# RMS norms handed on by rounded values, last squares summed on TensorE, and products of constants in TensorE's waits

**Profile.** The page is one execution under the profiler, slowest core; times in us unless marked ns, Lnnn a source line. Parts: engine busy times, 40 slices in busy tenths (PEclk is TensorE's granted clock), DMA queues, the critical chain, the costliest instruction groups (busy, mean ns, idle before and its releaser), DMA issues. The chain is left out here.

```text
span 3075.6 us, 38790 instructions
## 1 busy us (share of the span) xinstructions
PE 2896.1 (94%) x16100; PEld 2445.9 (80%) x16100; DVE 1446.9 (47%) x1607; ACT 1105.1 (36%) x1511; POOL 85.7 (3%) x92
## 2 busy tenths in 40 slices
PE   8898999999999899999898968899999999899999
PEld 7788999998986678888676767688887787678887
DVE  5664333233424544445466745544545765543322
ACT  5443332222232224332354434433223336444321
POOL 0000000002200000000000010000002000000000
PEclk9899999999999999999999989999999999899999
DMA  4212332323221135556322221355555221033322
GB/s 128 66 42 69 95 93 75 93 83 103 68 82 56 55 84 158 154 153 191 106 82 69 69 42 42 107 152 162 166 170 114 82 96 32 14 96 95 91 85 84
DMA packets 409375, 292.65 MB, mean 95 GB/s; under 512 B 24851, under 2 KB 388180, under 8 KB 409250
## 3 DMA queue, kind: packets, MB, share of 16 engines
q1 hardware_dynamic: 403210, 286.68, 32.1%
q0 software_dynamic: 1600, 3.55, 0.8%
q10 hardware_dynamic: 4440, 0.64, 0.2%
HBM read 286.16 MB, written 4.13 MB: 94 GB/s over the span
## 5 line engine op out<-in xcount | busy, mean ns | idle before, releaser
L197 DVE TENSOR_TENSOR w_lo<-w_raw,w_hi 128x2048 fp32r<-128x2048 f32 (+3 forms) x237 | 498.8, 2104 | 525.3 <-ACT w_hi L191 524.8
L191 ACT ACTIVATE w_hi<-w_raw 128x2048 fp32r<-128x2048 f32 (+3 forms) x237 | 416.1, 1756 | 259.0 <-PE ps L272 151.7
L270 PE MATMUL ps<-ffn_h_hi,w_hi 128*128 128x264 f32 (+1 forms) x1056 | 341.3, 323 | 6.6 <-DVE ffn_h_lo L380 6.6
L272 PE MATMUL ps<-ffn_h_hi,w_lo 128*128 128x264 f32 (+1 forms) x1056 | 340.4, 322 | 0.0
L271 PE MATMUL ps<-ffn_h_lo,w_hi 128*128 128x264 f32 (+1 forms) x1056 | 340.4, 322 | 0.0
L270 PE MATMUL ps<-up_act_hi,w_hi 128*128 128x512 f32 (+1 forms) x880 | 309.5, 352 | 0.0
L271 PE MATMUL ps<-up_act_lo,w_hi 128*128 128x512 f32 (+1 forms) x880 | 308.9, 351 | 0.0
L272 PE MATMUL ps<-up_act_hi,w_lo 128*128 128x512 f32 (+1 forms) x880 | 308.8, 351 | 0.0
L270 PE MATMUL ps<-up_h_hi,w_hi 128*128 128x512 f32 x704 | 279.5, 397 | 8.0 <-DVE up_h_lo L382 7.1
L271 PE MATMUL ps<-up_h_lo,w_hi 128*128 128x512 f32 x704 | 279.3, 397 | 0.0
L272 PE MATMUL ps<-up_h_hi,w_lo 128*128 128x512 f32 x704 | 278.8, 396 | 0.0
(11 more groups left out here) (543 smaller groups left out, 5410.3 us busy)
## 6 DMA issues: line engine op xcount, KB each, us to landing
mod_raw<-in_w_ada_dram SPq DMA_DIRECT2D x128, 384.0 KB, 3.9
w_raw<-in_ffn_w_gu_dram SPq DMA_DIRECT2D x88, 512.0 KB, 5.2
w_raw<-in_w_ffn_in_dram SPq DMA_DIRECT2D x88, 512.0 KB, 5.2
w_raw<-in_ret_w_in_dram SPq DMA_DIRECT2D x24, 1024.0 KB, 5.2
w_raw<-in_ffn_w_down_dram SPq DMA_DIRECT2D x32, 704.0 KB, 4.8
w_raw<-in_w_ffn_out_dram SPq DMA_DIRECT2D x32, 704.0 KB, 4.8
w_raw<-in_dsw_w_in_dram SPq DMA_DIRECT2D x18, 1024.0 KB, 5.0
w_raw<-in_gdn_w_in_dram SPq DMA_DIRECT2D x16, 1024.0 KB, 5.7
```

The costliest lines, as they stand in the source:

```text
L191: self.nc.scalar.activation(self.w_hi[:, s, 0:w.size], self.raw[:, s, 0:w.size], ACT.Copy).then_inc(self.hi_ready, 1)
L197: self.nc.vector.tensor_tensor(self.w_lo[:, s, 0:w.size], self.raw[:, s, 0:w.size], self.w_hi[:, s, 0:w.size].bitcast(F32), ALU.subtract). ...
L270: nc.tensor.matmul(out, w_hi, h_hi, start=first, stop=False)
L272: return nc.tensor.matmul(out, w_lo, h_hi, start=False, stop=last)
```

**Timings so far.**

| | before |
|---|---|
| median of 3 runs | 3081.69 us (3080.63 to 3082.3) |
| the profiled execution's own time | 3077.38 us |
| its span | 3075.6 us |
| mean granted clock of TensorE | 0.968 of full |
| TensorE matmuls busy | 2896.1 us (94%) |
| VectorE busy | 1446.9 us (47%) |
| ScalarE busy | 1105.1 us (36%) |
| DMA, mean | 95 GB/s |

**Task.**

```
y = x * rsqrt(mean(x * x, axis=-1) + 1e-6)      # both blocks
h = y * gain                                    # first block
h = y * gain * (1.0 + scale) + shift            # second block
x = x + mixer(h)                                # layer 0: RG-LRU + windowed attention
x = x + swiglu(h)                               # layer 1: retention
                                                # layer 2: gated delta rule
                                                # layer 3: dilated attention
```

**Patch.**

- `Normalized` hands on h_hi by itself: TensorE takes the two products with h_hi as soon as it is there and the one with h_lo after. The first chunk goes through in two halves of the tokens.
- `Squares` no longer adds the squares of the last chunk or the last two on VectorE. TensorE sums them with the accumulated ones, 64 columns wide, in one group of PSUM.
- `keep_busy` puts fp32 products of two constants (192 columns, the results are not read) into TensorE's order: 3 between the sums and the spread of a norm, 1 ahead of its first products, 7 more before the sums behind dilated attention, 3, 8 and 5 in the windowed attention, and 46 at the inverse of the delta rule.
- The split of the delta rule's second weight tile stands at the end of the feed-forward part before it, and no more between the block's start and its norm.
- The other callers (retention, delta rule, dilated attention) take `first_products` in place of `chunk_ready` in the same way.

```diff
@@ -250,6 +250,12 @@
         if w.trips > 1:
             trip(w.trips - 1, True)
+    def keep_busy(self, pe, products, bank):
+        for _ in range(products):
+            self.nc.tensor.matmul(self.ps[:, bank, 0:P + 64], self.ident[:], self.wide_ones[:], start=True, stop=True)
     def out_psum(self, q, cols):
         n = cols[1]
@@ -277,15 +283,17 @@
-    def __init__(self, K, cols, space):
-        self.K, self.cols, self.W = K, cols, T - cols[0]
+    def __init__(self, K, cols, space, w):
+        self.K, self.cols, self.W, self.M = K, cols, T - cols[0], w.cols // P
+        self.direct = min(self.M, 2)
+        self.bank = 0 if self.M * cols[1] == 4 else 5
         self.S = {k: v[0] for k, v in K.norm.items()}
         self.n = {k: v[1] for k, v in K.norm.items()}
         W = self.W
         self.acc, self.sq = space[:, 0:W], [space[:, (m + 1) * W:(m + 2) * W] for m in range(2)]
         self.blocks = 4 if W % P == 0 else 6
         self.rows = W // self.blocks
-        for k, by in (("squared", DC), ("added", DC), ("sums", 1), ("std", 1), ("spread", 1), ("rstd", 1)):
+        for k, by in (("squared", DC), ("added", DC - self.direct), ("sums", 1), ("std", 1), ("spread", 1), ("rstd", 1)):
             K.norm[k][1] += by
     def clear(self, dve):
@@ -299,18 +307,34 @@
     def add(self, dve, o, m):
         nc = self.K.nc
+        if isinstance(o, int) and o >= DC - self.direct:
+            return
         dve.wait_ge(self.S["squared"], o + (self.n["squared"] + 1))
         dve.wait_ge(self.S["added"], o + self.n["added"])
         nc.vector.tensor_tensor(self.acc, self.acc, self.sq[m % 2], ALU.add).then_inc(self.S["added"], 1)
-    def end_tensor(self, pe):
+    def end_tensor(self, pe, outs):
         K, nc = self.K, self.K.nc
         rows, w = self.rows, width(self.cols)
-        pe.wait_ge(self.S["added"], self.n["added"] + DC)
-        for b in range(self.blocks):
-            mm = nc.tensor.matmul(K.ps[0:rows, 5, b:b + 1], self.acc[:, b * rows:(b + 1) * rows], K.ones[:, 0:1],
-                                  start=True, stop=True)
+        pe.wait_ge(K.psum_free, outs - 1)
+        if self.M == 4:
+            K.keep_busy(pe, 7, 1)
+        for n in range(self.direct + 1):
+            if n == 0:
+                pe.wait_ge(self.S["added"], self.n["added"] + DC - self.direct)
+            else:
+                pe.wait_ge(self.S["squared"], self.n["squared"] + DC - self.direct + n)
+            part = self.acc if n == 0 else self.sq[(n - self.direct - 1) % 2]
+            for b in range(self.blocks):
+                mm = nc.tensor.matmul(K.ps[0:rows, self.bank, b * 64:(b + 1) * 64], part[:, b * rows:(b + 1) * rows],
+                                      K.ones[:, 0:64],
+                                      start=n == 0 and b == 0,
+                                      stop=n == self.direct and b == self.blocks - 1)
         mm.then_inc(self.S["sums"], 1)
+        K.keep_busy(pe, 3, self.bank + 1)
         pe.wait_ge(self.S["spread"], self.n["spread"] + 1)
         for s in range(self.cols[1]):
             mm = nc.tensor.matmul(K.ps[:, 6 + s, 0:w], K.ones[0:rows, :], self.sq[0][0:rows, s * w:(s + 1) * w],
@@ -320,7 +344,7 @@
     def end_scalar(self, act):
         K, nc = self.K, self.K.nc
         act.wait_ge(self.S["sums"], self.n["sums"] + 1)
-        nc.scalar.activation(K.std[0:self.rows, 0:self.blocks], K.ps[0:self.rows, 5, 0:self.blocks], ACT.Sqrt,
+        nc.scalar.activation(K.std[0:self.rows, 0:self.blocks], K.ps[0:self.rows, self.bank, 0:64 * self.blocks:64], ACT.Sqrt,
                              bias=K.eps[0:self.rows, :], scale=1.0 / D).then_inc(self.S["std"], 1)
     def end_vector(self, dve):
@@ -346,48 +370,82 @@
         if space is None:
             space = K.sb("normed_%d" % self.n["rstd"], [P, 3 * W], ctx=ctx)
         self.h = [space[:, m * W:(m + 1) * W] for m in range(3)]
+        self.c0, self.W = cols[0] - K.h_base, W
         for k in ("scaled", "hi", "lo"):
-            K.norm[k][1] += DC
-
-    def chunk_ready(self, pe, c):
-        pe.wait_ge(self.S["lo"], self.n["lo"] + c + 1)
+            K.norm[k][1] += DC + 1
+    def pieces(self):
+        half = self.W // 2
+        return [(0, 0, half, 1), (0, half, half, 2)] + [(c, 0, self.W, c + 2) for c in range(1, DC)]
+    def first_products(self, pe, outs, rows=DC):
+        K, nc = self.K, self.K.nc
+        K.keep_busy(pe, 1, 0)
+        for c, first, cols, done in self.pieces():
+            pe.wait_ge(self.S["hi"], self.n["hi"] + done)
+            for out, w, at, w_hi, w_lo in outs:
+                a, b = max(first, at - self.c0), min(first + cols, at - self.c0 + w)
+                if a >= b:
+                    continue
+                to = out[:, a - at + self.c0:b - at + self.c0]
+                h = K.h_hi[:, c, self.c0 + a:self.c0 + b]
+                nc.tensor.matmul(to, w_hi(c), h, start=c == 0 and a + self.c0 == at, stop=False)
+                nc.tensor.matmul(to, w_lo(c), h, start=False, stop=False)
+            if done == 1:
+                continue
+            pe.wait_ge(self.S["lo"], self.n["lo"] + done)
+            ends = []
+            for out, w, at, w_hi, w_lo in outs:
+                ends.append(nc.tensor.matmul(out, w_hi(c), K.h_lo[:, c, at:at + w], start=False, stop=c == DC - 1))
+        return ends
     def scalar(self, act):
-        K, nc, c0, end = self.K, self.K.nc, self.cols[0] - self.K.h_base, T - self.K.h_base
-        for c in range(DC):
-            act.wait_ge(self.S["scaled"], self.n["scaled"] + c + 1)
+        K, nc = self.K, self.K.nc
+        for c, first, cols, done in self.pieces():
+            act.wait_ge(self.S["scaled"], self.n["scaled"] + done)
+            at = slice(self.c0 + first, self.c0 + first + cols)
             if self.shift is None:
-                ins = nc.scalar.activation(K.h_hi[:, c, c0:end], self.h[c % 3], ACT.Copy)
+                ins = nc.scalar.activation(K.h_hi[:, c, at], self.h[c % 3][:, first:first + cols], ACT.Copy)
             else:
-                ins = nc.scalar.activation(K.h_hi[:, c, c0:end], self.h[c % 3], ACT.Identity, bias=self.shift[:, c:c + 1])
+                ins = nc.scalar.activation(K.h_hi[:, c, at], self.h[c % 3][:, first:first + cols], ACT.Identity,
+                                           bias=self.shift[:, c:c + 1])
             ins.then_inc(self.S["hi"], 1)
     def vector(self, dve):
-        K, nc, cols, c0 = self.K, self.K.nc, self.cols, self.cols[0]
-
-        def scale(c):
+        K, nc, cols = self.K, self.K.nc, self.cols
+        spans = [(self.cols[0] + s * width(cols), K.ps[:, 6 + s, 0:width(cols)]) for s in range(cols[1])]
+        def scale(c, first, w, done):
             if c >= 3:
-                dve.wait_ge(self.S["lo"], self.n["lo"] + c - 2)
-            nc.vector.scalar_tensor_tensor(K.spans(self.h[c % 3], cols), K.spans(K.x[:, c, c0:T], cols),
-                                           self.gain[:, c:c + 1], K.ps[:, 6:6 + cols[1], 0:width(cols)],
-                                           ALU.mult, ALU.mult).then_inc(self.S["scaled"], 1)
-
-        def rest(c):
-            dve.wait_ge(self.S["hi"], self.n["hi"] + c + 1)
-            hi, lo = (h[:, c, c0 - K.h_base:T - K.h_base] for h in (K.h_hi, K.h_lo))
-            hi = hi.bitcast(F32)
+                dve.wait_ge(self.S["lo"], self.n["lo"] + c - 1)
+            if w == self.W:
+                out, x = K.spans(self.h[c % 3], cols), K.spans(K.x[:, c, cols[0]:T], cols)
+                rstd = K.ps[:, 6:6 + cols[1], 0:width(cols)]
+            else:
+                out, x = self.h[c % 3][:, first:first + w], K.x[:, c, cols[0] + first:cols[0] + first + w]
+                rstd = K.ps[:, 6 + first // width(cols), first % width(cols):first % width(cols) + w]
+            nc.vector.scalar_tensor_tensor(out, x, self.gain[:, c:c + 1], rstd, ALU.mult, ALU.mult)\
+                .then_inc(self.S["scaled"], 1)
+        def rest(c, first, w, done):
+            dve.wait_ge(self.S["hi"], self.n["hi"] + done)
+            hi, lo = (h[:, c, self.c0 + first:self.c0 + first + w] for h in (K.h_hi, K.h_lo))
+            hi, src = hi.bitcast(F32), self.h[c % 3][:, first:first + w]
             if self.shift is None:
-                ins = nc.vector.tensor_tensor(lo, self.h[c % 3], hi, ALU.subtract)
+                ins = nc.vector.tensor_tensor(lo, src, hi, ALU.subtract)
             else:
-                ins = nc.vector.scalar_tensor_tensor(lo, self.h[c % 3], self.shift[:, c:c + 1], hi,
-                                                     ALU.add, ALU.subtract)
+                ins = nc.vector.scalar_tensor_tensor(lo, src, self.shift[:, c:c + 1], hi, ALU.add, ALU.subtract)
             ins.then_inc(self.S["lo"], 1)
         dve.wait_ge(self.S["rstd"], self.n["rstd"])
-        scale(0)
-        for c in range(1, DC):
-            scale(c)
-            rest(c - 1)
-        rest(DC - 1)
+        pieces = self.pieces()
+        scale(*pieces[0])
```

(77 more changed lines are left out.)

**Effect.** About level: a run takes 0.34% less time than it did.

The changed kernel takes 3068.7 us (median of 11 runs, 3064.73 to 3076.19) against 3080.31 us (11 runs, 3077.75 to 3085.82). The ratio is 0.9966, with a 95% interval of 0.9959 to 0.9974: 11.6 us or 0.34% faster. The predicted time was 3051 us and its range began at 3038 and ended at 3065.

The account below looks back on a forecast made before the run. TensorE bounds nearly everywhere, waiting at norm boundaries on a chain through ScalarE and VectorE. Six norms 22 us, first norm 2, delta rule 5, inverse 2, attention 1: 32 us less, near 3050; predicted 3051 us, range 3038 to 3065.

Parts of the forecast that it names:

- The bound at the boundary of a norm, a chain through ScalarE and VectorE: At a norm's boundary, TensorE waits on a chain through ScalarE and VectorE, then works at the lower clock.
- 5 us a norm with the clock held, 22 us for six norms: At six norms: 5 us each with the clock held, about 2 without; 12 to 30 in all, 22 taken.
- The earlier first product, 1.5 us: At a norm, half a chunk without its subtraction lets TensorE start about 1.5 us earlier.
- The constants hold the clock: At a norm, constant products holding the clock shrink the spread from 1.97 to about 1 us; first tile at full clock.
- The sums, 0.69 us off the chain: At each of seven norms, one add of 0.69 us leaves the chain before the sums.
- The delta rule, 5 us: At the delta rule's norm, the 2.29 us split, with ScalarE's ahead of it, leaves the path: 5 us in all.
- The first norm, 2 us: At the first norm, behind the prologue, the change gives 2 us.
- The inverse, 2 us: At the inverse, 46 constant products fill about 15.5 us of TensorE's 20.98 us wait and save about 2.
- Attention, 1 us: Attention runs at clock 0.50, but VectorE is busy 13.37 of 14 us there, so 1 us is counted.
- The way to the other side, constants that overrun their waits: Constants overrun waits (inverse: some 31 us against 20.98), clock stays low, 10 us lost there: 3092 us; chance of slower 0.02.

**Why the prediction was wrong.**

- **The bound at the boundary of a norm, a chain through ScalarE and VectorE: right.** What counted is how much earlier VectorE begins to scale. From the last product to the first scale the seven norms became 9.1 us shorter in sum.
- **5 us a norm with the clock held, 22 us for six norms: wrong, and this is the step that failed.** The prediction took the start of the first product and TensorE's speed in the first tile as gain, with VectorE as a limit that left 2 us. It did not follow VectorE past the last chunk. Behind the eight chunks stands the split of the second weight tile, a table load of 1.28, w_hi of 1.92 and w_lo of 2.29 us, and from the first scale to its end pass 14.1 to 15.9 us before and 14.4 to 16.2 us after. From the last product to the start of the second tile, five of the six norms became 2.3, 3.0, 1.8, 2.0 and 1.6 us shorter and the sixth, behind dilated attention, 2.6 us longer: 8.2 us in sum and not 22. The end of that w_lo moved by only 4.2 us in sum; the rest was time that TensorE still had behind it before. What TensorE gained beyond that ended as waits of 0.9 to 2.1 us for w_lo at five norms, 7.7 us in all. With that split thinned to 16 of 2048 columns at these five norms the same six stretches were 22.9 us shorter than before the change, and the kernel took 3053.3 us, 15.4 us less than the changed kernel; the same thinning in the kernel before took 3081.5 us, no gain. That pair shows that the change turned the split, together with the table load ahead of it, into the bound, and that this is why most of the expected gain stayed out. Both thinned kernels lack 76 table loads of ScalarE, the one ahead of this split among them; how much the table load ahead of the split counts by itself stays open, and so does why the clock was better in the thinned kernel, which made some of the 15.4 us.
- **The earlier first product, 1.5 us: it came (0.98 us behind the scale and not 2.29), and no gain of it by itself was seen.** With whole chunks and the old order put back the kernel took 3067.1 us against 3068.7.
- **The constants hold the clock: half right, and no gain of them by themselves was seen.** The clock was 1.00 from 1115 to 1122 us around the norm of the second feed-forward part, and the spread over the partitions fell from 1.97 to 1.13 us. But without any constant product it took 1.12 us there; it ran at full clock at five of seven norms with them and at four without. In the first tile behind that norm the clock was 0.88 and not 1. Without any constant product the kernel took 3068.4 us against 3068.7, with room for some 4 us to each side.
- **The sums, 0.69 us off the chain: it came at the second feed-forward part (3.26 to 2.59 us from the last product to the root), 1.2 to 1.4 us at three other norms, 0.2 at two.** The price was missed: TensorE sums two or three parts in place of one. Behind dilated attention 24 records of them took 5.38 us at 1.2 GHz, where 8 had taken 1.87, and that norm became 2.3 us longer up to the first scale.
- **The delta rule, 5 us: nearly right.** Moving the split alone gave 4.1 us.
- **The first norm, 2 us: right in size.** The w_lo that ends at 55.4 us before ends 1.7 us earlier, and with whole chunks and the old order put back only 0.2 us earlier.
- **The inverse, 2 us: wrong.** The 46 products took 15.12 us, as estimated, but 6.01 us of idle time were left before the DMA landed. The clock fell again (0.58 from 1786 to 1792 us), and the 24 records took 5.24 us against 5.17. The Trainium skill, TensorE: Matmul & The Clock Gate, Part 1, says that the clock gate follows how busy TensorE has been recently; the trace agrees, a fill that ends 6 us early kept nothing.
- **Attention, 1 us: nothing came.** The lead over the kernel before was 1.7 us at the weight tile that ends at 117 us and 1.5 us at the one at 233 us, with attention between them.
- **The way to the other side, constants that overrun their waits:** the prediction feared this at the inverse, where it did not happen. It happened in small at the norm behind dilated attention: at 1.2 GHz the three constants took 2.23 us and the spread began 0.5 us later than without them. What cost more was another piece, the longer sums.

The main cause of the 11.6 us is that VectorE begins to scale earlier behind the norms, 9.1 us in sum in the traces, one profiled execution of each kernel. By runs, 4.1 us of it is the delta rule's split taken out of the way (3075.9 us alone), and with the last squares summed on TensorE the kernel reached 3072.9 us, though the intervals of these two overlap. The last 4 us up to 3068.7 come with the constants or with the new order, one of them being enough; how they bring it was not shown, and the intervals leave room for less.

**What to carry to other kernels.**

When an engine is made to start earlier or to run faster, follow its feeder past the point where the change ends, to the next thing it owes: here the split that stands behind the last chunk set the pace, not the chunks. In the profile two engines can be level without a wait that shows it, and leaving a suspected piece of work out of both kernels, before and after, tells whether it is the bound. Look at what else such an edit changes: here it also took out 76 table loads. Constant products that keep the clock up brought nothing here where another engine was the bound behind them, nor where they ended 6 us ahead of the wait's end.

**What the runs showed of the hardware.**

- The same 24 records of fp32 matmul, at the same place of the same instruction order, took 5.38 us in the changed kernel's trace, 3.00 with whole chunks put back and 3.23 with the split thinned, and 5.35 in each of the two kernels without constants. At 5.38 the granted clock was 0.50, at 3.00 it was 0.94. So the clock of a short stretch behind a wait differed between kernels that are the same there; each has one trace, so how far it differs between executions of one kernel was not shown. The changed kernel's runs spread over 11.5 us, those of before over 8.1. The Trainium skill, TensorE: Matmul & The Clock Gate, Part 1, calls the warm-up "run-variable": the same kernel shows different numbers of slow matmuls at its start. These traces fit that, and do not test it.
- 67 us less of 1.2 GHz (the granted clock's records have 199 us of it before and 132 after) brought 8 us of span. Without constants there were 175 us of it, and the time was the same.
- A table load of ScalarE took 1.28 us, and the activation behind it began 0.02 us later. The Trainium skill, ScalarE: Activation LUTs, What ACT_TABLE_LOAD costs, gives about 1283 ns for the load, with which the trace agrees, and about 1380 ns more for a drain. The measurement differs there and decides: the activation ahead ended at 1130.94 and the one behind began at 1132.26 us, 1.32 us for the whole switch.
- With the first trips of the loops written out, 76 of ScalarE's table loads were gone, 43 to 3 at the weights' rounding and 40 to 4 at the feed-forward part's activation.
